# A recurrent mixer moved out of a mixed stage, beside a part of the projection before it

### What is the reference?

```python
h = jnp.einsum('bsd,dc->bsc', x, w_in[layer])            # 2048 x 1024 @ 1024 x 3784
a_q, a_ckv, a_iq, a_ik, a_iw, a_gate, b_q, b_f, b_i, b_gate = jnp.split(h, SPLIT_POINTS, axis=-1)
o_lat = _dsa_mixer(...)        # index scores, top 256 keys of each query, attention over them
o_b = _hgrn2_mixer(b_q, b_f, b_i, lb_all[layer])         # recurrent, 4 heads of 128
...
y = jnp.einsum('bsc,cd->bsd', jnp.concatenate([o_a, o_b], axis=-1), w_o[layer])
x = _layer_norm(DEEPNORM_ALPHA * x + y, ln_g[layer], ln_b[layer])

# in _dsa_mixer, for each block of 128 queries
dots = jnp.einsum('bqhd,bsd->bqhs', iqb, ik) * idx_scale
score = jnp.einsum('bqh,bqhs->bqs', iwb * w_scale, jax.nn.relu(dots))
_, sel = lax.top_k(score, k_sel)

# in _hgrn2_mixer
f = lbh + (1.0 - lbh) * jax.nn.sigmoid(f_raw)
state = (jnp.exp(b_last)[..., None] * state + jnp.einsum('bhsk,bhsv->bhkv', kn * jnp.exp(b_last - bn), vn))
```

### What does the change do?

The second projection makes only the last 2,048 columns, those of the recurrent mixer, in four groups; under the first group it writes the turned halves of x to DRAM (`turned`). A new stage of sixteen steps follows: each runs one chunk of the recurrent mixer beside four of the 64 units (16 tiles by four groups of 434) of the other 1,736 columns, whose turned input is read back from DRAM; weights for the next group are read and split in six of the steps. `second_mixers` runs without the recurrent mixer, and its index scores go through four PSUM banks and four `rel` buffers where they had two. In layer one, step 16 has no output product, and step 17 makes those of tiles 14 and 15 together with one stream of weights. The functions that stream units (`rest_...`) take sizes from their buffers' object.

```diff
@@ program
-            second_projection(nc, c, x2, w['w_in_2'], proj2, spans((0, COLS2)), raw)
+            wt = Split(Buffers(nc, own, "second"), "ws", [P, KD, 512])
+            second_projection(nc, c, x2, w['w_in_2'], proj2, SECOND_FIRST, SECOND_REST[0][0], raw, wt, turned)
+            recurrent_mixer(nc, c, w, proj2, mixed2, turned, raw, wt)
         second_mixers(nc, c, w, proj2, mixed2, table, onehot, x2, out)
...
+SECOND_FIRST = spans((H_Q, COLS2))
+SECOND_REST = [[(n, H_Q // 4)] for n in range(0, H_Q, H_Q // 4)]
+SECOND_UNITS = len(SECOND_REST)
+SECOND_WEIGHTS = {0: 1, 1: 1, 4: 2, 5: 2, 8: 3, 9: 3}
...
@@ second_projection, sync
+                        if g == 0:
+                            for a, half in enumerate((hT.hi, hT.lo)):
+                                sp.dma_start(turned[t, a], half[:, :, t * P:(t + 1) * P].bitcast(F32))\
+                                  .then_inc(s.spilled, 16)
-                        if t == 1 and g + 1 < len(groups):
+                        if t == 1:
                             weights(g + 1)
...
+def second_rest_buffers(B, w, hT, proj, big, raw, wt):
+    b = Named()
+    b.groups, b.count, b.weights, b.pad, b.bank, b.round_at = SECOND_REST, SECOND_UNITS, SECOND_WEIGHTS, 0, 4, 0.3
+    b.w_v, b.hT_d, b.proj, b.big = w.rearrange("(k p) n -> p k n", p=P), hT, proj, big
+    b.raw = raw[:, 0:KD // 2]
+    b.wt = [wt, Split(B, "gw", [P, KD, 512])]
+    b.hT = Split(B, "ghT", [P, 3, KD, P])
+    b.stage = B.sb("gstage", [P, 2, 512])
+    return b
...
+def recurrent_mixer(nc, c, w, proj, mix, turned, raw, wt):
...
+        hb = hgrn_buffers(B, big, y)
+        rest = second_rest_buffers(B, w['w_in_2'], turned, proj, big, raw, wt)
+        recurrent_setup(nc, c, w, proj, hb, rest)
...
+        for i in range(TILES):
+            with step(nc, HGRN_SIGNALS + REST_SIGNALS + "stored") as (block, s):
+                branches = [hgrn_chunk(c, hb, s, proj, i), rest_products(rest, s, i)]
...
@@ second_mixers
-                if k < TILES:
-                    branches.append(hgrn_chunk(c, hb, s, proj, k))
...
@@ index_scores
+    BANKS = (0, 1, 6, 7)
...
-            if n >= 2:
-                act.wait_ge(s.summed, n - 1)
-            act.activation(rel[:, n % 2, 0:wd], big[:, n % 2, 0:wd], ACT.Relu).then_inc(s.relus, 1)
+            if n >= 4:
+                act.wait_ge(s.summed, n - 3)
+            act.activation(rel[:, n % 4, 0:wd], big[:, BANKS[n % 4], 0:wd], ACT.Relu).then_inc(s.relus, 1)
...
-            if n >= 2:
-                pe.wait_ge(s.relus, n - 1)
+            if n >= 4:
+                pe.wait_ge(s.relus, n - 3)
...
@@ fox_rwkv_and_gating
-                else:
+                elif k < TILES:
                     branches.append(out_product(c, ob, s, k - 2))
+                elif k > TILES:
+                    branches.append(out_last_two(c, ob, s))
...
+def out_last_two(c, b, s):
...
+                pe.wait_ge(arrived[q % OUT_SLOTS], 16 * (q // OUT_SLOTS + 1))
+                for i, (bank, hi, lo, m, x) in enumerate(b.two):
...
+                    pe.matmul(bank, hi[:, j], whi, start=(j == 0), stop=False)
+                    p = pe.matmul(bank, lo[:, j], whi, start=False, stop=False)
+                p.then_inc(s.o_used, 1)
```

More of the change, by code:

```diff
@@ L217, in __init__, with second_projection @@
         self.lo = B.sb(f"{name}_lo", shape, F32R)
-def second_projection(nc, c, x, w, out, groups, raw):
+def second_projection(nc, c, x, w, out, groups, after, raw, wt, turned):
     w_v = w.rearrange("(k p) n -> p k n", p=P)
@@ L234, in second_projection @@
         with step(nc, "w_in w_hi w_lo w_free product act_copied dve_copied stored0 stored1 stored2 stored3 "
-                      "x_in0 x_in1 x_in2 turned x_hi x_lo") \
+                      "x_in0 x_in1 x_in2 turned x_hi x_lo spilled") \
                 as (block, s):
@@ L308, in _, with next_hi, next_lo @@
                         mm.then_inc(s.product, 1)
+            def next_hi(act, g, width):
+                act.wait_ge(s.w_in, 16 * KD * g)
+                for k in range(KD):
+                    if k < KD - 1:
+                        act.wait_ge(s.w_free, (KD - 1) * (g - 1) + k + 1)
+                    else:
+                        act.wait_ge(s.product, TILES * g)
+                    act.activation(wt.hi[:, k, 0:width], raw[:, k, 0:width], ACT.Copy).then_inc(s.w_hi, 1)
+            def next_lo(dve, g, width):
+                for k in range(KD):
+                    dve.wait_ge(s.w_hi, KD * g + k + 1)
+                    dve.tensor_tensor(wt.lo[:, k, 0:width], raw[:, k, 0:width],
+                                      wt.hi[:, k, 0:width].bitcast(F32), ALU.subtract).then_inc(s.w_lo, 1)
             def tile_hi(act, t):
@@ L333, in _ @@
                     if g:
[L334 to L340, removed]
+                        next_hi(act, g, width)
+                    for k in range(KD) if g == 0 else ():
                         act.activation(wt.hi[:, k, 0:width], raw[:, k, 0:width], ACT.Copy).then_inc(s.w_hi, 1)
-                        if g == 0 and k in (4, 7):
+                        if k in (4, 7):
                             tile_hi(act, (k - 4) // 3)
@@ L351, in _ @@
                 for g, (n0, width) in enumerate(groups):
-                    for k in range(KD):
+                    if g:
+                        next_lo(dve, g, width)
+                    for k in range(KD) if g == 0 else ():
                         dve.wait_ge(s.w_hi, KD * g + k + 1)
@@ L367, in _ @@
                 copy_out(dve, dve.tensor_copy, TILES * len(groups) - 1, groups[-1][1])
+                next_lo(dve, len(groups), after[1])
+                dve.wait_ge(s.w_lo, KD * (len(groups) + 1))
 class Named:
@@ L407, in rest_raw @@
         at = 0
-        for c0, width in REST[g]:
+        for c0, width in b.groups[g]:
             sp.dma_start(b.raw[:, k, at:at + width], b.w_v[:, half * (KD // 2) + k, c0:c0 + width]).then_inc(arrived, 16)
@@ L413, in rest_round @@
 def rest_round(act, pool, b, g, half, hi, lo, arrived):
-    wt, width = b.wt[g % 2], sum(wd for _, wd in REST[g])
+    wt, width = b.wt[g % 2], sum(wd for _, wd in b.groups[g])
     k0 = half * (KD // 2)
     if act:
-        act.wait_ge(arrived, 16 * (KD // 2) * len(REST[g]))
+        act.wait_ge(arrived, 16 * (KD // 2) * len(b.groups[g]))
         for k in range(KD // 2):
@@ L478, in rest_products @@
 def rest_products(b, s, stage):
[L481 to L486, removed]
+    first = stage * b.count
+    units = range(first, first + b.count)
+    last = TILES * len(b.groups)
+    g_next = b.weights.get(stage)
+    half = int(b.weights.get(stage - 1) == g_next)
+    at = lambda j, part: 0.005 + 0.97 * (j + part) / b.count
     stored = (s.g_stored0, s.g_stored1)
@@ L494, in sync @@
             rest_raw(b, sp, s.gw_in, g_next, half)
-        for j in range(UNITS):
+        for j in range(b.count):
             u = first + j
@@ L498, in sync @@
             sp.wait_ge(s.g_product, j + 1)
-            if j < UNITS - 1 and u + 3 < last:
+            if j < b.count - 1 and u + 3 < last:
                 rest_tile(b, sp, gt_in[j % 3], u + 3)
@@ L503, in sync @@
             n0 = 0
-            for c0, width in REST[u // TILES]:
+            for c0, width in b.groups[u // TILES]:
                 t = u % TILES
-                sp.dma_start(b.proj[PAD + t * P:PAD + (t + 1) * P, c0:c0 + width], b.stage[:, j % 2, n0:n0 + width])\
+                sp.dma_start(b.proj[b.pad + t * P:b.pad + (t + 1) * P, c0:c0 + width], b.stage[:, j % 2, n0:n0 + width])\
                   .then_inc(stored[j % 2], 16)
@@ L510, in sync @@
         for r in range(2):
[L511 to L514, removed]
+            sp.wait_ge(stored[r], 16 * sum(len(b.groups[u // TILES]) for u in units[r::2]))
+        ahead = [j % 3 for j in range(b.count - 1) if first + j + 3 < last]
+        if first + b.count < last:
+            for n in range(3):
+                sp.wait_ge(gt_in[n], 32 * (ahead.count(n) + int(n == 2)))
     def tensor(pe):
@@ L518, in tensor @@
             g = u // TILES
-            wt, sums = b.wt[g % 2], b.big[:, 6 + j % 2, 0:sum(wd for _, wd in REST[g])]
+            wt, sums = b.wt[g % 2], b.big[:, b.bank + j % 2, 0:sum(wd for _, wd in b.groups[g])]
             width = sums.shape[-1]
@@ L535, in copy_out @@
         u = first + j
-        width = sum(wd for _, wd in REST[u // TILES])
+        width = sum(wd for _, wd in b.groups[u // TILES])
         eng.wait_ge(s.g_product, j + 1)
         if j >= 2:
-            eng.wait_ge(stored[j % 2], 16 * sum(len(REST[v // TILES]) for v in units[j % 2:j:2]))
-        copy(b.stage[:, j % 2, 0:width], b.big[:, 6 + j % 2, 0:width]).then_inc(copied, 1)
+            eng.wait_ge(stored[j % 2], 16 * sum(len(b.groups[v // TILES]) for v in units[j % 2:j:2]))
+        copy(b.stage[:, j % 2, 0:width], b.big[:, b.bank + j % 2, 0:width]).then_inc(copied, 1)
     def scalar(act):
-        for j in range(0, UNITS, 2):
```

(200 more changed lines are left out.)

41 lines of the change are left out of this document (11 added, 30 removed).

### What did one profiled run look like?

One profiled execution on the slowest core, in us unless ns is written; L12 is line 12 of the kernel. 1 busy time (PEld: TensorE's weight loads), 2 busy tenths in 40 slices (PEclk: granted clock), 3 DMA queues, 4 the chain that ended last, 5 costly groups with the idle time before them and its releaser, 6 DMA issues. The chain is left out here.

```text
span 5112.9 us, 65596 instructions
## 1 busy us (share of the span) xinstructions
PE 4291.5 (84%) x23426; PEld 3165.8 (62%) x23426; DVE 2636.8 (52%) x5393; ACT 1918.9 (38%) x3900; POOL 736.3 (14%) x755
## 2 busy tenths in 40 slices
PE   7996999985579999999969999977788887777679
PEld 5885777774466666666647888853344444454467
DVE  3113444445555554444412111138889988888546
ACT  3112323224332333333312010123677776767721
POOL 3102111000010000000000000013222333344400
PEclk9998999986578888787879999976587888787789
DMA  5326656664356555544473212120100000101033
GB/s 185 120 109 224 223 196 223 206 206 155 107 181 213 195 186 172 164 159 155 135 241 117 78 66 81 56 68 17 38 19 19 19 19 19 38 19 36 32 130 117
DMA packets 303238, 606.34 MB, mean 119 GB/s; under 512 B 48456, under 2 KB 80876, under 8 KB 302748
## 3 DMA queue, kind: packets, MB, share of 16 engines
q1 hardware_dynamic: 302912, 602.13, 34.8%
HBM read 467.74 MB, written 134.27 MB: 118 GB/s over the span
## 5 line engine op out<-in xcount | busy, mean ns | idle before, releaser
L2923 PE MATMUL ds_big<-ds_ikT,ds_iqT 64*128 64x512 f32 (+3 forms) x608 | 374.6, 746 | 77.8 <-ACT ds_iqT L2900 53.6
L3390 POOL TENSOR_TENSOR ds_E<-ds_bT 128x256 f32<-128x256 f32 x112 | 72.0, 642 | 2399.4 <-ACT ds_bT L3359 2225.6
L301 PE MATMUL g_acc<-g_ws_hi,g_hT_hi 128*128 128x512 f32 (+1 forms) x1024 | 386.0, 377 | 0.0
L302 PE MATMUL g_acc<-g_ws_lo,g_hT_hi 128*128 128x512 f32 (+1 forms) x1024 | 384.5, 375 | 0.0
L303 PE MATMUL g_acc<-g_ws_hi,g_hT_lo 128*128 128x512 f32 (+1 forms) x1024 | 384.4, 375 | 0.0
L529 PE MATMUL mm_big<-mm_gw_hi,mm_ghT_hi 128*128 128x512 f32 (+1 forms) x768 | 322.4, 420 | 31.2 <-PEq L134 31.2
L2979 DVE TENSOR_SCALAR_CACHE_REDUCE ds_seen<-ds_eq,ds_num 128x2048 uint16<-128x2048 uint16 (+13 forms) x224 | 331.3, 1479 | 26.0 <-issue 3.9
L531 PE MATMUL mm_big<-mm_gw_hi,mm_ghT_lo 128*128 128x512 f32 (+1 forms) x768 | 302.7, 394 | 0.0
L530 PE MATMUL mm_big<-mm_gw_lo,mm_ghT_hi 128*128 128x512 f32 (+1 forms) x768 | 301.8, 393 | 0.0
L3019 ACT ACTIVATE ds_signs<-ds_lo,ds_at 128x2048 bf16<-128x2048 uint16 (+13 forms) x224 | 291.5, 1301 | 1.5
L328 DVE COPY g_stage<-g_acc 128x512 f32<-128x512 f32 (+1 forms) x64 | 41.5, 649 | 459.2 <-PE g_acc L303 459.2
(11 more groups left out here) (526 smaller groups left out, 10128.5 us busy)
## 6 DMA issues: line engine op xcount, KB each, us to landing
fox_ow<-halves SPq DMA_DIRECT2D x640, 256.0 KB, 3.3
mm_ghT_hi<-turned SPq DMA_DIRECT2D x96, 512.0 KB, 3.9
mm_ghT_lo<-turned SPq DMA_DIRECT2D x96, 512.0 KB, 5.3
proj<-g_stage SPq DMA_DIRECT2D x112, 256.0 KB, 2.0
proj<-mm_gstage SPq DMA_DIRECT2D x80, 256.0 KB, 5.0
mm_x<-proj SPq DMA_DIRECT2D x64, 256.0 KB, 3.9
second_raw<-in_w_in SPq DMA_DIRECT2D x56, 256.0 KB, 4.0
proj<-fp_stage SPq DMA_DIRECT2D x48, 256.0 KB, 2.0
```

Of the source, the lines that this page charges most:

```text
L301: pe.matmul(sums, hT.hi[:, k, tile], wt.hi[:, k, 0:width], start=(k == 0), stop=False)
L302: pe.matmul(sums, hT.hi[:, k, tile], wt.lo[:, k, 0:width], start=False, stop=False)
L2923: pe.matmul(big[:, n % 2, 0:wd], iqT[o, h // 2], b.ikT[o, x:x + wd], start=True, stop=True)\
```

### How long did it take before?

| | |
|---|---|
| median of 3 runs (range) | 5108.59 us (5107.18 to 5115.64) |
| the profiled execution's own time, its span | 5114.47 us, 5112.9 us |
| busy share of the span: PE, DVE, ACT, POOL | 84%, 52%, 38%, 14% |
| second projection, in the trace | from about 2690 to 3345 us |
| mixers of layer two, in the trace | from about 3345 to 4890 us |

### Did it help?

The edit cost 5.6% of the run time.

The changed kernel took 5398.7 us (median of 4 runs, 5385.3 to 5399.2) against 5109.6 us before (median of 4, one run more than in the table further up): a ratio of 1.0559 with a 95% interval of 1.0542 to 1.0575, so it is slower by 289 us.

A forecast was written before the change was run, and what follows sets the result against it. Three successive stages set the time: second projection (TensorE), layer two's mixers (VectorE), last two output tiles (weight stream). New steps +815, copy +20, columns -280, shared stream -38, mixers -340 sum to +177: 5285 us, range 5160 to 5400.

The forecast's parts named there:

- The projection falls by 260 us, 280 for the columns less 20 for the copy: Second projection: 1,736 of 3,784 columns leave, 655 us become about 375 (-280); copying the turned input to DRAM gives back about 20.
- One weight stream for two output tiles saves 38 us: Last two output tiles: sharing one weight stream of 10.5 MB saves about 38 us at 284 GB/s.
- Sixteen steps at 50 us, 815 us with setup: New stage: the recurrent mixer's chain over five engines takes 50 us a step, 800 for sixteen, 815 with setup.
- The columns' matmuls fit between the chain's: New steps: the 96 narrow matmuls of a step, some 20 us at full clock, fit between the recurrent mixer's work.
- The mixers fall by 340 us: Layer two's remaining mixers: less VectorE work, ReLU waits and accumulation, last steps shortening most; estimated -340 us.
- The way to the other side: New steps and mixers: chain takes 40 us a step, VectorE's remainder nearly gapless (-390), about 5075 us; chance of faster 0.11.
- GpSimd's part alone: Recurrent mixer's last step beside the other mixers, before the change: of 58 us between y's, GpSimd's part takes 40.

### Why was the prediction right in direction and short in size?

**The main cause.** The recurrent mixer is a chain of short operations that goes round over GpSimd, ScalarE, TensorE and VectorE. Beside the other mixers, whose steps VectorE set, its sixteen chunks cost 276 us: taking it out of that stage, with the index still in two banks, shortened the stage from 1547.9 to 1272.3 us, or by up to 27 us more, as far as the variation from run to run allows. In steps of its own it costs its full length, 54 us a chunk and 888 us with setup, and that is so with or without the columns beside it (54.2 and 54.9 us a step). The exposure is 888 - 276 = +612 us. Against it stand the columns, which came off the projection and cost nothing under the chain (-301), the banks (-29), the output tiles (-33) and 13 us in layer one ahead of the changed steps; the copy of the turned input costs +35. The sum is +271, the difference of the two traces.

The 54 us are the length of the chain with every step begun only when all engines have ended the one before. The head of a chunk, 12.6 to 14.3 us in which GpSimd waits, needs nothing of the state that the chunk before leaves; whether it could start under that chunk's tail was not tested.

The prediction said 5285 us, slower by 177; measured were 5398.7, slower by 289, 1 us inside its range of 5160 to 5400. That it lies inside is luck: the two large misses, 73 us in the new steps and 36 us in the mixers, went the same way, and 13 us of layer one that are not the change's went the other. Point by point:

- *The projection falls by 260 us, 280 for the columns less 20 for the copy.* It fell by 266: 301 for the columns, 35 back for the copy. The 280 was too low by its own figures, as 1,736 of 3,784 columns are 300 of the stage's 655 us in proportion; it more than made up for the copy, which was put too low by 15.
- *One weight stream for two output tiles saves 38 us.* From the last addition of tile 13 to that of tile 15 it was 97.3 us before (2579.2 to 2676.5) and 64.4 after (2566.2 to 2630.6): -33. The other 13 us of layer one are not the change's to claim: in three other kernels with the layer one of the changed kernel, the projection's first matmul came at 2650.5, 2654.4 and 2658.4 us, against 2642.1 there.
- *Sixteen steps at 50 us, 815 us with setup.* This is the term with the largest miss: 54.2 us a step and 888 in all. The estimate took 8 us off the 58 us that a step had in company, for the other mixers' absence. GpSimd waited 14.3 us for the head of the chain in the old last step and 12.6 to 14.3 us in the new ones, so the head was hardly shorter, and a step without weight splitting took 53.0 us; six steps got some 4.3 us of weight splitting on GpSimd besides, which brings the mean to 54.2; and the setup ahead of the first step took 20 us (3050.5 to 3071.0), not 15.
- *The columns' matmuls fit between the chain's.* Right: with them put back into the projection the step took 54.9 us, and with the recurrent chunk left out instead, the columns alone took 25.2 us a step.
- *The mixers fall by 340 us.* They fell by 304. VectorE's work fell by 257 us, as the chain's own operations left and the accumulation got quicker. Its idle time shrank by only 47 us, because new waits for the attention's products took the place of old ones: of one maximum operation it was 8.8 us before and 30.7 after, of the other 12.5 and 39.7. These products themselves took longer, 764 ns each instead of 657, at a granted clock of 0.70 of full speed in this stage where it was 0.76 with the chain's matmuls in it. What this slower clock costs of the 36 us was not separated.

The products before, and after the change the products and the two maximum operations that wait for them:

```profile
L3258 PE MATMUL ds_big<-ds_cT,ds_ql 128*128 128x512 f32 (+3 forms) x316 | 179.6, 657 | 0.7 <-ACT ds_ql L3156 0.7
...
L3399 PE MATMUL ds_big<-ds_cT,ds_ql 128*128 128x512 f32 (+3 forms) x320 | 213.2, 764 | 7.0 <-DVE ds_mx L3337 4.9
...
L3337 DVE CUSTOM_DVE_ANT_0 ds_L<-ds_big,ds_sel 128x512 f32<-128x512 f32 (+3 forms) x96 | 56.5, 588 | 30.7 <-PE ds_big L3399 28.1 <-PE ds_big L3405 1.6 <-issue 0.7
L3337 DVE CUSTOM_DVE_ANT_0 ds_L<-ds_big,ds_L 128x512 f32<-128x512 f32 (+3 forms) x64 | 40.8, 638 | 39.7 <-PE ds_big L3399 38.6 <-issue 0.7 <-POOL ds_L L3288 0.2
```

The way to the other side, 40 us a step and 390 us off the mixers, was far off in the step: the chain alone takes 54.9 us. The prediction took the last 40 us of the old step for GpSimd's part alone, which is a misreading: of these 40.2 us GpSimd was busy for 28.8, 2.5 of them with the attention's work, and the rest were its waits for the other engines of the chain. The Trainium skill ("Perfetto Trace Analysis", Optimization Strategy) says that regimes with different busiest engines may gain from being interleaved. The runs agree from the other end: the chain cost 276 us interleaved with VectorE's work and 888 us in steps of its own, while the columns, interleaved with the chain, added nothing to it: that stage took 888 us with them and 896 without.

What stays open: the medians differ by 289 us and the two traces by 271; the traced execution of the changed kernel is 13 us shorter than its median and that of the kernel before 5 us longer, and which stage varies from run to run was not followed up, beyond the 16 us by which the start of the projection moved.

### What carries over to other kernels?

A chain of small dependent operations over several engines has two prices: its own busy time on the engine that sets the stage it lies in, and its whole length when it stands alone. Before moving it, price both, and ask whether the work that fills its gaps makes up the difference: here sixteen chunks of 54 us each took in matmuls that alone need steps of 25 us, and the move took them out of a stage in which they had cost 17 us each. The sign of such a chain here was a stage where the busiest engine worked for 71% of the time and the engines' waits pointed at one another; taking the other work away did not shorten it.

### What did the runs show of the hardware that was not expected?

Work added to TensorE did not lengthen the chain. With the columns TensorE was busy for 566 of 800 us and its granted clock was 0.85 of full speed on average, so at 2.4 GHz for most of the stretch; without them it was busy for 346 of 800 us at 0.57, so mostly at 1.2 GHz, and the 128-wide matmuls of the levels took 436 ns instead of 298. The step took 54.9 us without them and 54.2 with them, or 53.0 in the steps that hold no weight splitting.

With GpSimd's instructions beside them, some of VectorE's operations took longer and others did not. In the mixers GpSimd was busy for 531 of 1548 us before and for 77 of 1244 after the recurrent mixer had left. The accumulation of the scores, which reads two operands from SBUF besides its scalar, took 823 ns before and 696 without the recurrent mixer and with the same two banks, over the same mix of widths. Within the trace of the kernel before, of those of 512 columns that stand singly in the timeline, the 75 with practically no GpSimd instruction beside them took 0.75 us on average, and the 60 with one for over half of their time 1.09. The small update of the search's candidate took 249 ns before and 178 after. The count of the threshold search, which reads one, took 1479 ns in both; over 2048 columns it took 2.35 us with GpSimd at work beside it and without. Rows of the kernel before:

```profile
L2979 DVE TENSOR_SCALAR_CACHE_REDUCE ds_seen<-ds_eq,ds_num 128x2048 uint16<-128x2048 uint16 (+13 forms) x224 | 331.3, 1479 | 26.0 <-issue 3.9
...
L2983 DVE SCALAR_TENSOR_TENSOR ds_num<-ds_num 128x1 f32<-128x1 f32 x224 | 55.8, 249 | 17.3 <-issue 0.4
```

and after:

```profile
L3120 DVE TENSOR_SCALAR_CACHE_REDUCE ds_seen<-ds_eq,ds_num 128x2048 uint16<-128x2048 uint16 (+13 forms) x224 | 331.3, 1479 | 23.7 <-issue 0.4
...
L3124 DVE SCALAR_TENSOR_TENSOR ds_num<-ds_num 128x1 f32<-128x1 f32 x224 | 39.9, 178 | 17.5 <-issue 0.8
```

The Trainium skill ("SBUF — State Buffer", Who interferes with whom) states that a VectorE instruction with two SBUF inputs contends with a GpSimd instruction that reads SBUF, and one with a single SBUF input, outside the two-port modes, does not. The traces agree: 823 against 696 ns for the one, 1479 ns twice for the other.
